# HGRN step reordered, GLA squares moved beside the scan, first x in four loads, last stage with buffers of its own and two weight slots

## The chip, the cores and the metric

One Trainium2 chip, all 8 NeuronCores, each with one sequence of 2048 tokens and 16 of the 128 single-token samples; the cores exchange nothing. The metric is the device time of one execution in microseconds (us), that of the slowest core.

## The reference, cut to what matters

```python
h = x @ w_in                     # gq gk gv gr ga | hq hf hi hr | mg_a mg_b
# branch A (GLA, 4 heads, dk 128, dv 256)
log_alpha = log_sigmoid(ga @ w_gate_lr + b_gate_lr) / 16
o_a, s_gla  = chunked_gated_linear(gq * dk**-0.5, gk, gv, log_alpha, s_gla)
p_a = (rmsnorm(o_a) * g_a * silu(gr)) @ w_br_gla
# branch B (HGRN2, 8 heads, 128 x 128)
f = lb + (1 - lb) * sigmoid(hf)
o_b, s_hgrn = chunked_gated_linear(silu(hq), (1 - lb) * sigmoid(-hf), hi, log(f), s_hgrn)
p_b = (rmsnorm(o_b) * g_b * silu(hr)) @ w_br_hgrn
y = (sigmoid(mg_a) * p_a + sigmoid(mg_b) * p_b) @ w_out
out = layernorm(2**0.25 * x + y) * ln_g + ln_b
```

The prompt starts from zero states, the samples from stored ones, and all new states are outputs. D is 1024; matmuls take bf16, states and sums are f32.

## The kernel before, in words

Five engine programs are written out by hand and meet at semaphores. PE has the matmuls, ACT the functions (with a table load wherever the function set changes), DVE and POOL (GpSimd) the elementwise work, SP most of the DMAs; POOL issues the loads that cast f32 to bf16 (x, weights). Each engine takes its list in order, so a wait holds up all that is behind it.

**Steps.** 32 steps s, each 512 tokens (block b = s % 4) of one unit u = s // 4: units 0 to 3 are a GLA head each (s 0 to 15), units 4 to 7 two HGRN heads each (s 16 to 31). A step projects its block (`pe_fm`, L625: "q", "k", "r" or "f", "q", "r"; `pe_v`, L637), makes the decay (ACT ln, DVE scan L1218, ACT exp to `Eb` and `g`), QI and keT, and leaves the recurrence to the next step, which calls the step before it p: scores (`pe_mm1`, L651), state update (`pe_update`, L667, from `kd`, the transpose of keT that SP does by DMA in `sp_keys`, L333), state (`dve_state`, L1212), its copy (`pool_conv`, L482), output (`pe_output`, L682 and L687), squares (ACT, L995 for GLA, L1000 for HGRN), their sum over channels on PE (`pe_ssq`, L695, L699), 1/rms (`act_rstd`, L1009, L1012), the product with the gate on POOL (`pool_t1`, L458) and onT on DVE (`dve_on`, L1229). Four PSUM banks R go round in a ring: a fifth result waits for the reader of the first (`pe_bank`). O and X hold outputs and updates.

**GLA step.** In ACT's list the gate of step s+1 (exp, ln, wait for the scan, exp L989, exp L990) stands ahead of the squares of p (L995); PE has `pe_ssq` last in its step. The small matmul of the samples' keys (L754) stands ahead of the second half of v.

**HGRN step.** PE: f, f, scores, q, update, r, output, r, output, v, v, ssq. ACT: tanh of f, silu of q and r, squares, table, ln (L914), exp, rstd, table. POOL: QI (L421) and then t1. One of 32 groups of 4 sample states goes along with each step from s = 2 (`pe_outer` L773, `dve_update` L1291, `pool_copy` L501, SP's load and store of S0, rows `krow` and `vrow`).

**Start.** POOL issues wga, wlr, the first x block whole, three weight parts, x of the samples (xs), x blocks 1 to 3, then its constants. PE starts at the first x block.

**Merge.** 40 items (dc, b), 4 x 8 matmuls each (L841): two gates and two branch products of 128 output channels over 413 tokens; ACT tanh (L1084), DVE two products (L1344, L1348), POOL the sum to mT (L435). The first ten alternate dc 0 and 1; dc 2 begins at item 10. The weights of one dc are a slot of wu; there are four slots, and `pool_fw` refills one behind the last item of its dc. The rest of step 31 (scores to onT) is woven into items 0 to 5 by number.

**Last stage.** 17 tiles of 128 tokens (the last has 16), 16 matmuls each (L857). DVE adds x (`xt`, 8 buffers that load, are worked on in place and store; SP reloads one when its store has landed, `sp_x`, L356, L357) and sums (L1359), nm = -mean, ACT squares (L940), ln, exp, x * r + shift (L956), DVE times lng (L1383), POOL plus lnb (L453), SP stores.

```python
    def act_squares(e, p):                       # L993
        e.wait_ge(o_done.s, o_done.at(p.s, 1))
        e.activation(out=sqr, in_=O[:], func=AF.Square)
    def pe_bank(e, key, reader, *tag):           # L513
        n = len(ring)
        if n >= 4:
            before, before_tag = ring[n - 4]
            e.wait_ge(before.s, before.at(*before_tag))
```

Of the kernel before, what the change touches and what calls it, by code (L numbers as in the profile page):

```python
# [11 lines left out]
D = 1024  # L12
T = 2048
# [76 lines left out]
def build_program(known):  # L90
# [128 lines left out]
    ld_x = [sig(f"ld_x{b}") for b in range(5)]  # L219
    ld_w = [[sig(f"ld_w{i}_{j}") for j in range(4)] for i in range(2)]  # L220
# [39 lines left out]
    def sp_program(e):  # L260
        e.dma_start(out=negb[:], in_=bgl_d).then_inc(ld_c.s, ld_c.up(by=16))
        e.dma_start(out=lbp[:], in_=lbp_d).then_inc(ld_lbp.s, ld_lbp.up(by=16))
        e.dma_start(out=gcol[:], in_=ng_d).then_inc(ld_gc.s, ld_gc.up(by=16))

        e.wait_ge(fill_done.s, fill_done.at("v", 0, 0))
        for k in range(2):
            sp_load(e, k)
        for s in range(34):
            if s < 16:
                sp_keys(e, steps[s], 0)  # L270
            if s == 1:
                sp_rows(e, 0)
            k = s - 2
            if k < 0:
# [29 lines left out]
        e.wait_ge(f1_done.s, f1_done.at(last_of[5], 3))  # L304
        for ti in range(4):
            sp_x(e, ti)
        e.wait_ge(f1_done.s, f1_done.at(len(items) - 1, 3))
        for ti in range(4, 7):
            sp_x(e, ti)
        for ti in range(ntile):  # L310
            if ti + 7 < ntile:
                sp_x(e, ti + 7)
            r0 = ti * 128
            m = min(128, TT - r0)
            e.wait_ge(y_pool.s, y_pool.at(ti))
            e.dma_start(out=y_d[r0:r0 + m, :], in_=xt[ti % 8][0:m, :]).then_inc(
                st_y[ti % 8].s, st_y[ti % 8].up(ti, by=16))
        for i in range(8):
            e.wait_ge(st_y[i].s, st_y[i].at(ntile - 1 - (ntile - 1 - i) % 8))

    def sp_keys(e, st, h):
# [4 lines left out]
        last = s - 2 if s < 17 else s - 1  # L326
        if last >= 0 and s < 17 and not (s == 16 and h == 1):
            e.wait_ge(u_done.s, u_done.at(last, 0, 3))
        elif s == 16:
            e.wait_ge(u_done.s, u_done.at(15, 0, 3))  # L330
        elif s > 16:
            e.wait_ge(u_done.s, u_done.at(last, h, 3))
# [19 lines left out]
    def sp_x(e, ti):  # L352
        r0 = ti * 128
        m = min(128, TT - r0)
        if ti >= 8:
            e.wait_ge(st_y[ti % 8].s, st_y[ti % 8].at(ti - 8))  # L356
        e.dma_start(out=xt[ti % 8][0:m, :], in_=xtok_d[r0:r0 + m, :]).then_inc(  # L357
            ld_xt[ti % 8].s, ld_xt[ti % 8].up(ti, by=16))


    def pool_program(e):
        e.dma_start(out=wga[:].rearrange("p c t -> p (c t)"), in_=wga_d).then_inc(ld_wga.s, ld_wga.up(by=16))
        e.dma_start(out=wlr[:], in_=wlr_d).then_inc(ld_wlr.s, ld_wlr.up(by=16))
        e.dma_start(out=xT[:, :, 0:BLK], in_=xb_d[0].rearrange("p (c t) -> p c t", c=8)).then_inc(
# [1110 lines left out]
```

## Time and profile before

| | us |
|---|---|
| median of 3 runs (lowest, highest) | 944.87 (944.57, 945.05) |
| profiled execution | 942.47 |
| its span, first to last instruction, slowest core | 940.9 |
| spans of the 8 cores | 928.9 to 940.9 |
| PE busy | 823.0 (87%) |
| DVE, ACT, POOL busy | 489.2, 466.8, 367.2 |

The span lies 1.6 us under the profiled execution's own time. PE's busy time is modelled from pipelined matmuls; the other engines' is measured. Times in the rows count from the start of the span of core 6, the slowest.

### The profile page before, as it was taken

Reading aid. Unit: us, or ns where it says so; the run is one execution under the profiler, and the core shown is the slowest. Engines: PE = TensorE matmul, PEld = TensorE weight load, DVE = VectorE, ACT = ScalarE, POOL = GpSimd, SP = SyncE. Lnnn points to the kernel's source line nnn. Section 1 sums busy time; section 2 is a strip of 40 time slices with the busy share of each in tenths; the row PEclk is TensorE's granted clock in tenths of the full one; section 3 lists DMA queues with packets and bytes.
Section 4 is the critical chain, followed back from the end, with each engine's and each line's share of the span. In section 5 each row is a group of like instructions: output and inputs, shape, how many; then the busy total and the mean of one; then the engine's idle time right before and its main releaser. Section 6 shows DMA issues by size and latency. Waiting matters only on the chain.

```text
span 940.9 us, 17777 instructions; the slowest of 8 cores (928.9 to 940.9 us)
## 1 busy us (share of the span) xinstructions
PE 823.0 (87%) x5661; PEld 474.4 (50%) x5716; DVE 489.2 (52%) x954; ACT 466.8 (50%) x752; POOL 367.2 (39%) x365
## 2 busy tenths in 40 slices
PE   3778998988989988988988998778999999999981
PEld 1445554655656545655555565444555555554430
DVE  1235565657664767677667676742222111223864
ACT  2445555564555776676776676624211111113864
POOL 4023433433434554544654544542122211111654
PEclk9999999999999999999999999987999999999996
DMA  9962532622644342632543443260153600202555
GB/s 116 169 95 74 124 102 74 129 96 64 141 100 105 94 114 59 129 79 80 135 87 78 102 117 70 75 134 23 46 91 58 110 13 1 90 1 90 157 179 207
DMA packets 53177, 89.57 MB, mean 95 GB/s; under 512 B 30448, under 2 KB 35776, under 8 KB 51936
## 3 DMA queue, kind: packets, MB, share of 16 engines
q1 hardware_dynamic: 42384, 59.00, 21.2%
q0 software_dynamic: 10704, 29.44, 19.7%
q8 instruction: 49, 0.80, 0.4%
q14 instruction: 40, 0.33, 0.1%
HBM read 85.18 MB, written 26.28 MB: 118 GB/s over the span
## 4 chain that ended last, share of the span: by engine, by line
PE 65%; DMA 10%; ACT 8%; issue 7%; DVE 6%; POOL 1%; SPq 1%; POOLq 0%; ACTq 0%; DVEq 0%
PE R L841 23%; PE R L625 23%; PE R L637 8%; DMA y<-xt 5%; DMA kd<-keT 2%; DMA xT<-xs 2%; DVE g L1218 2%; PE X L667 2%; ACT L883 1%; PE R L651 1%; PE O L682 1%; DVE P L1212 1%; PE R L742 1%; DVE S L1291 1%; ACT rst L1009 1%
## 5 line engine op out<-in xcount | busy, mean ns | idle before, releaser
L625 PE MATMUL R<-xT,wu 128*128 128x512 bf16 x1263 | 303.5, 386 | 1.3 <-issue 0.6
L625 PEld LDWEIGHTS R<-xT,wu 128*128 128x128 bf16 x1280 | 123.0, 99 | 134.3 <-issue 8.8
L841 PE MATMUL R<-xT,wu 128*128 128x413 bf16 (+1 forms) x640 | 124.6, 349 | 6.3 <-DVE m L1344 4.0
L637 PE MATMUL R<-wu,xT 128*128 128x256 bf16 x1024 | 120.4, 273 | 1.4
L841 PE MATMUL R<-onT,wu 128*128 128x413 bf16 (+1 forms) x640 | 119.8, 340 | 0.0
L482 POOL TENSOR_TENSOR Sbf<-P,EbL 128x512 bf16<-128x512 f32 x64 | 65.7, 1036 | 133.1 <-DVE P L1212 133.1
L435 POOL TENSOR_TENSOR mT<-m,thb 128x413 bf16<-128x413 f32 (+1 forms) x40 | 42.2, 1056 | 173.8 <-DVE thb L1348 173.8
L637 PEld LDWEIGHTS R<-wu,xT 128*128 128x128 bf16 x1024 | 96.7, 98 | 16.7 <-issue 5.4
L458 POOL TENSOR_TENSOR G<-G,rst 128x512 f32<-128x512 f32 x64 | 79.9, 1269 | 49.5 <-ACT rst L1012 47.9
L1344 DVE SCALAR_TENSOR_TENSOR m<-tha,R 128x413 f32<-128x413 bf16 (+1 forms) x40 | 23.4, 585 | 140.5 <-PE R L841 136.8
L970 ACT ACTIVATE G<-R 128x512 f32<-128x512 f32 x64 | 38.2, 597 | 111.3 <-PE R L625 69.9
L841 PEld LDWEIGHTS R<-xT,wu 128*128 128x128 bf16 x640 | 63.6, 100 | 58.8 <-issue 12.3
L1084 ACT ACTIVATE tha<-R 128x413 bf16<-128x413 f32 (+1 forms) x40 | 20.6, 516 | 145.3 <-PE R L841 145.1
L841 PEld LDWEIGHTS R<-onT,wu 128*128 128x128 bf16 x640 | 62.9, 98 | 50.5 <-issue 1.8
L1218 DVE TENSOR_TENSOR_SCAN g<-msk,g 128x512 f32<-128x512 bf16 x48 | 64.6, 1345 | 39.7 <-ACT g L983 36.1
L1212 DVE SCALAR_TENSOR_TENSOR P<-P,EbL,X 128x128 f32<-128x128 f32 (+1 forms) x180 | 69.9, 390 | 22.3 <-PE X L667 5.6
L1291 DVE SCALAR_TENSOR_TENSOR S<-S,s_e,R 128x128 f32<-128x128 f32 (+1 forms) x192 | 61.0, 387 | 39.3 <-PE R L773 29.3
L473 POOL COPY EbL<-Eb 128x4 f32<-128x4 f32 x48 | 25.9, 540 | 109.3 <-ACT Eb L989 77.9
L501 POOL CAST S0b<-S 128x1024 bf16<-128x1024 f32 x32 | 33.2, 1036 | 64.2 <-DVE S L1291 60.1
L1229 DVE SCALAR_TENSOR_TENSOR onT<-O,gcol,G 128x512 bf16<-128x512 f32 x64 | 46.5, 744 | 18.2 <-POOL G L458 18.0
L453 POOL TENSOR_TENSOR xt<-xt,lnb 128x1024 f32<-128x1024 f32 (+1 forms) x17 | 40.0, 2353 | 37.9 <-DVE rs L1376 36.7
L1223 DVE CAST vbf<-R 128x512 bf16<-128x512 f32 x64 | 43.0, 677 | 18.7 <-PE R L637 18.2
(142 smaller groups left out, 1121.8 us busy)
## 6 DMA issues: line engine op xcount, KB each, us to landing
S<-s SPq DMA_DIRECT2D x32, 512.0 KB, 4.1
s<-S SPq DMA_DIRECT2D x32, 512.0 KB, 2.7
wu<-wh POOLq DMA_DIRECT2D x16, 512.0 KB, 6.6
wu<-fw POOLq DMA_DIRECT2D x8, 1024.0 KB, 9.4
xt<-xtok SPq DMA_DIRECT2D x16, 512.0 KB, 4.3
y<-xt SPq DMA_DIRECT2D x16, 512.0 KB, 5.0
wu<-wg POOLq DMA_DIRECT2D x12, 512.0 KB, 12.3
xT<-xb POOLq DMA_DIRECT2D x4, 1024.0 KB, 31.2
```

The costliest lines, as they stand in the source:

```text
L435: e.tensor_tensor(mT[:, dc, t0:t0 + n], m1[k % 2][:, 0:n], thb[k % 2][:, 0:n], op=ALU.add).then_inc(mt_pool.s, mt_pool.up(k))
L453: e.tensor_tensor(x[0:m, :], x[0:m, :], lnb[0:m, :], op=ALU.add).then_inc(y_pool.s, y_pool.up(ti))
L458: e.tensor_tensor(G[p.w2][:, j, :], G[p.w2][:, j, :], rst[:, 0 if p.gla else j, :], op=ALU.mult).then_inc(t1_pool.s, t1_pool.up(p.s, j))
L482: e.tensor_tensor(Sbf[p.w2][:, :, vs], P[:, :, vs], ebl[:].unsqueeze(2).broadcast_to([128, 4, 128]), op=ALU.mult).then_inc(conv_pool.s, co ...
L625: mm = e.matmul(bank, lhsT=wu[st.slot][:, col:col + 128], rhs=xT[:, c, st.t0:st.t0 + BLK], start=(c == 0), stop=(c == 7))
L637: mm = e.matmul(bank[:, j * 256:(j + 1) * 256], lhsT=xT[:, c, t0:t0 + 128], rhs=wu[st.slot][:, st.wv + c * 256:st.wv + (c + 1) * 256], sta ...
L841: mm = e.matmul(bank[:, 0:n], lhsT=w[:, w0 + c * 128:w0 + (c + 1) * 128], rhs=rhs, start=(c == 0), stop=(c == 7))
L1212: e.scalar_tensor_tensor(P[:, c, vs], P[:, (c + 3) % 4, vs], decay, add, op0=ALU.mult, op1=ALU.add).then_inc(st_dve.s, st_dve.up(p.s, h, c))
L1218: e.tensor_tensor_scan(g[i][:], msk[:].rearrange("p c t -> p (c t)"), g[i][:], 0.0, op0=ALU.mult, op1=ALU.add).then_inc(scan_dve.s, scan_d ...
L1223: e.tensor_copy(vbf[st.w2][:, 2 * i:2 * i + 2, :].rearrange("p c t -> p (c t)"), bank_of["v", st.s, i]).then_inc(v_dve.s, v_dve.up(st.s, i))
L1229: e.scalar_tensor_tensor(onT[:, vc, p.t0:p.t0 + BLK], O[:, j * 512:(j + 1) * 512], gcol[:, vc:vc + 1], G[p.w2][:, j, :], op0=ALU.mult, op1 ...
L1291: up = e.scalar_tensor_tensor(S[:, n, lo:lo + w], S[:, n, lo:lo + w], s_e[u % 2][:, h, q:q + 1], bank[:, j * 256 + lo:j * 256 + lo + w], o ...
```

## The change

In six places; the cut diff follows.

- **Start:** the first x block comes in four DMAs of two channel groups each, ahead of all else on POOL; wga, wlr and xs come over SP as f32 (in `fin` and `P`) and DVE casts them; x blocks 1 to 3 are issued after POOL's constants. PE runs matmuls on a zeroed tile while it waits. Step 1 has scores and update of step 0 ahead of its own projections. SP's first two S0 loads come after the transpose of step 1.
- **GLA step:** the squares of p stand between ln and the scan wait of the next gate; `pe_late` moves behind the second half of v.
- **HGRN step:** PE: f, f, scores, ssq of the step before p, v, scores, v, q, updates, q, r, outer, r, outputs. ACT: tanh, ln of rstd(s-2), ln, exp of rstd(s-2), exps, table, silus of q and r, squares. DVE: scans before states. POOL: t1(s-2), EbL, conv, QI. So rms and gate product of a step lie two steps behind it.
- **Merge:** `pool_fw` has two slots, both in wu[0]; rstd of step 31 moves from item 2 to 4, its t1 to 5, its onT to 6.
- **Last stage:** 17 x buffers in wu and onT, 6 result buffers yt. DVE makes (x + nm) * lng into yt, ACT scales it by r, POOL adds lnb.
- **SP:** in HGRN steps the transposes come ahead of the S0 store, but for s % 4 == 1; x tiles 0 to 3 wait for step 31's "r", 4 and 5 for dc 6, the rest for the last item.

```diff
     def pool_program(e):
-        e.dma_start(out=wga[:]..., in_=wga_d)
-        e.dma_start(out=wlr[:], in_=wlr_d)
-        e.dma_start(out=xT[:, :, 0:BLK], in_=xb_d[0]...)
+        for j in range(4):
+            e.dma_start(out=xT[:, 2 * j:2 * j + 2, 0:BLK], in_=xb_d[0, :, j * 1024:(j + 1) * 1024]...)
...
-            if k in last_of and items[k][0] < 4:
+            if k in last_of and dc < 6:
                 e.wait_ge(f1_done.s, f1_done.at(k, 3))
-                pool_fw(e, items[k][0] + 4)
+                pool_fw(e, dc + 2)
...
     def pool_fw(e, dc):
-        i = dc % 4
-        e.dma_start(out=wu[i // 2][:, (i % 2) * 4096:(i % 2 + 1) * 4096], in_=fw_d[dc])
+        i = dc % 2
+        e.dma_start(out=wu[0][:, i * 4096:(i + 1) * 4096], in_=fw_d[dc])
...
     def pe_program(e):
+        pe_zeros(e, 14)
...
     def pe_gla(e, st, p):
+        if s == 1:
+            pe_mm1(e, p, 0)
+            pe_update(e, p, 0)
+            e.wait_ge(ld_x[1].s, ld_x[1].at())
+            pe_ga(e, 1)
...
     def pe_hgrn(e, st, p):
         pe_fm(e, st, "f", 0)
         pe_fm(e, st, "f", 1)
         pe_mm1(e, p, 0)
-        pe_fm(e, st, "q", 0)
+        if s > 16:
+            pe_ssq(e, steps[s - 2])
+        pe_v(e, st, 0)
         if p.nh == 2:
             pe_mm1(e, p, 1)
+        if s % 4 == 3:
+            pe_sample_ssq(e, (s - 7) // 4)
+        pe_v(e, st, 1)
         pe_early(e, s)
-        pe_update(e, p, 0)
+        pe_fm(e, st, "q", 0)
+        for h in range(p.nh):
+            pe_update(e, p, h)
         pe_fm(e, st, "q", 1)
...
         pe_fm(e, st, "r", 0)
-        pe_output(e, p, 0)
+        pe_mid(e, s)
         pe_fm(e, st, "r", 1)
...
+        pe_late(e, s)
+        for h in range(p.nh):
+            pe_output(e, p, h)
...
     def act_gla_gate(e, st, p):
         e.activation(out=g[i][:], in_=g[i][:], func=AF.Ln, ...)
+        if p is not None:
+            act_squares(e, p)
         e.wait_ge(scan_dve.s, scan_dve.at(s, 0))
...
             (DVE, HGRN step)
-                dve_on(e, pp, 0)
+                dve_v(e, st, 0)
                 if p.nh == 2:
                     dve_masked(e, p, 1)
+                dve_scan(e, st, 0)
+                dve_v(e, st, 1)
+                dve_scan(e, st, 1)
                 dve_early(e, s)
-                for h in range(p.nh):
-                    dve_state(e, p, h)
...
+                for h in range(2):
+                    if h < p.nh:
+                        dve_state(e, p, h)
+                    dve_on(e, pp, h)
...
     (last stage)
-            e.activation(out=x, in_=x, func=AF.Identity, scale=r[0:m, 0:1], bias=r[0:m, 1:2])
+            e.wait_ge(ln_dve.s, ln_dve.at(ti, "g"))
+            e.activation(out=y, in_=y, func=AF.Copy, scale=r[0:m, :])
...
+            if ti >= 6:
+                e.wait_ge(st_y[ti % 6].s, st_y[ti % 6].at(ti - 6))
+            e.scalar_tensor_tensor(y, x, nm, lng, op0=ALU.add, op1=ALU.mult)
```

## Rows read from the trace of the kernel before

**Rows 1.** Busy time by stage: start, GLA, HGRN, merge begin, merge rest, last stage
```profile
core 6: us, PE busy (x) PEld busy (x) DVE busy (x) ACT busy (x) POOL busy (x), PEclk, DMA share, GB/s
0.00:63.30 63.30, 35.50 (x227) 18.76 (x230) 13.73 (x30) 21.51 (x33) 13.98 (x30) 0.97 1.01 139
63.30:288.90 225.60, 201.99 (x1554) 125.09 (x1567) 138.21 (x264) 126.74 (x203) 87.05 (x96) 0.98 0.39 97
288.90:608.40 319.50, 290.69 (x2262) 173.33 (x2292) 222.52 (x456) 211.79 (x332) 166.15 (x161) 0.99 0.40 94
608.40:655.30 46.90, 34.10 (x203) 18.62 (x205) 19.12 (x45) 15.92 (x23) 18.38 (x19) 0.82 0.41 87
655.30:857.20 201.90, 201.85 (x1155) 112.54 (x1153) 43.45 (x76) 40.13 (x76) 40.63 (x41) 1.00 0.22 48
857.20:940.90 83.70, 58.86 (x266) 26.06 (x270) 52.21 (x86) 50.70 (x86) 41.05 (x18) 0.89 0.54 178
```

**Rows 2.** Waits, PE, 63 to 285 us: total us, times, longest us
```profile
PE X L695 <- ACT sqr L995: 15.1, 8, 2.2
PE R L754 <- DVE s_kb L1259: 5.7, 3, 1.9
```

**Rows 3.** Timeline, one GLA step: start us, us; in brackets the idle time before
```profile
224.72 1.00 ACT L995 ACTIVATE sqr<-O 128x1024 bf16<-128x1024 f32 x1
...
226.08 0.38 PE L695 MATMUL X<-sqr,ones_g 128*128 128x512 bf16 x1 [2.16 <-ACT sqr L995]
```

**Rows 4.** Busy time, one round of four HGRN steps, columns as in rows 1
```profile
387.20:466.80 79.60, 72.17 (x571) 43.23 (x578) 57.09 (x119) 53.89 (x84) 43.02 (x43) 1.00 0.42 97
```

**Rows 5.** Groups by form, 289 to 608 us: busy us, mean ns of one
```profile
L458 POOL TENSOR_TENSOR G<-G,rst 128x512 f32<-128x512 f32 x32 | 39.9, 1268 | 5.9 <-ACT rst L1012 4.3
...
L914 ACT ACTIVATE g<-th,c,nc 128x512 f32<-128x512 f32 x32 | 24.3, 806 | 0.2
...
L930 ACT ACT_TABLE_LOAD x16 | 20.5, 1283 | 0.3
...
L1009 ACT ACTIVATE rst<-X,eps_t 128x1024 f32<-128x1024 f32 x14 | 15.3, 1094 | 0.0
```

**Rows 6.** Timeline, one HGRN step: POOL, the two scans, the two projections of f
```profile
422.82 1.04 POOL L501 CAST S0b<-S 128x1024 bf16<-128x1024 f32 x1 [3.62 <-DVE S L1291]
423.14 1.80 DVE L1218 TENSOR_TENSOR_SCAN g<-msk,g 128x512 f32<-128x512 bf16 x1 [0.51 <-ACT g L914]
...
425.44 1.21 DVE L1218 TENSOR_TENSOR_SCAN g<-msk,g 128x512 f32<-128x512 bf16 x1
...
424.93 3.62 PE L625 MATMUL R<-xT,wu 128*128 128x512 bf16 x16
```

**Rows 7.** Timeline of PE at the start, and landing times of L333 (first 80 us)
```profile
15.22 3.56 PE L592 MATMUL R<-xT,wga 128*16 128x512 bf16 x8 [15.22 <-DMA xT<-xb]
...
49.54 1.01 PE L667 MATMUL X<-vbf,kd 128*128 128x256 bf16 x4 [4.33 <-DMA kd<-keT]
...
DMA to landing us min/median/max: 2.4/15.5/16.3
```

**Rows 8.** Waits, PE, 612 to 660 us
```profile
PE R L841 <- DVE m L1344: 4.0, 1, 4.0
PE R L651 <- DVE keT L1164: 3.7, 1, 3.7
PE R L773 <- DMA vrow<-s_v: 2.8, 1, 2.8
```

**Rows 9.** Line L468, the eight loads of merge weights: issue to landing
```profile
DMA to landing us min/median/max: 8.3/9.4/16.4
```

**Rows 10.** Last stage: DVE's product with lng, POOL's sum, the last tile's squares
```profile
893.32 2.09 DVE L1383 TENSOR_TENSOR xt<-xt,lng 128x1024 f32<-128x1024 f32 x1
...
905.89 1.23 DVE L1383 TENSOR_TENSOR xt<-xt,lng 128x1024 f32<-128x1024 f32 x1
...
L453 POOL TENSOR_TENSOR xt<-xt,lnb x17: 2327/2356/2371, 870.4 to 934.7; 128x1024 f32<-128x1024 f32 x16, 16x1024 f32<-16x1024 f32 x1
...
926.03 1.15 ACT L940 ACTIVATE sqj<-xt,nm 16x1024 bf16<-16x1024 f32 x1 [0.47 <-DVE nm L1362]
```

More of the change, by code:

```diff
@@ L270, in sp_program @@
                 sp_keys(e, steps[s], 0)
+            elif s < 32 and s % 4 != 1:
+                for h in range(2):
+                    sp_keys(e, steps[s], h)
             if s == 1:
+                for k in range(2):
+                    sp_load(e, k)
                 sp_rows(e, 0)
@@ L280, in sp_program @@
                 st_S0[sl].s, st_S0[sl].up(k, by=16))
+            if 16 <= s < 32 and s % 4 == 1:
+                for h in range(2):
+                    sp_keys(e, steps[s], h)
             if k + 1 < 32:
@@ L315, in sp_program @@
             e.wait_ge(y_pool.s, y_pool.at(ti))
[L316 to L319, printed above, removed]
+            e.dma_start(out=y_d[r0:r0 + m, :], in_=yt[ti % 6][0:m, :]).then_inc(
+                st_y[ti % 6].s, st_y[ti % 6].up(ti, by=16))
+        for i in range(6):
+            e.wait_ge(st_y[i].s, st_y[i].at(ntile - 1 - (ntile - 1 - i) % 6))
     def sp_keys(e, st, h):
@@ L385, in pool_program @@
         e.memset(msk[:, :, 0:1], 0.0).then_inc(const_pool.s, const_pool.up("msk"))
+        for b in range(1, 4):
+            e.dma_start(out=xT[:, :, b * BLK:(b + 1) * BLK],
+                        in_=xb_d[b].rearrange("p (c t) -> p c t", c=8)).then_inc(ld_x[b].s, ld_x[b].up(by=16))
         pool_ebl(e, steps[0], 0)
@@ L514, in pe_program @@
     def pe_program(e):
-        e.wait_ge(ld_x[0].s, ld_x[0].at())
-        e.wait_ge(ld_wga.s, ld_wga.at())
-        pe_ga(e, 0)
-        e.wait_ge(ld_wlr.s, ld_wlr.at())
+        e.wait_ge(const_dve.s, const_dve.at("zero"))
+        pe_zeros(e, 14)
+        bank = pe_bank(e, ("ga", 0), ga_act, 0)
+        e.wait_ge(const_dve.s, const_dve.at("wga"))
+        for c in range(8):
+            if c % 2 == 0:
+                e.wait_ge(ld_x0[c // 2].s, ld_x0[c // 2].at())
+            mm = e.matmul(bank[0:16, :], lhsT=wga[:, c, :], rhs=xT[:, c, 0:BLK], start=(c == 0), stop=(c == 7))
+            if c % 2 == 1 and c < 7:
+                pe_zeros(e, 8)
+        mm.then_inc(fill_done.s, fill_done.up("ga", 0))
+        e.wait_ge(const_dve.s, const_dve.at("wlr"))
         pe_a(e, steps[0])
+        pe_zeros(e, 8)
         e.wait_ge(const_pool.s, const_pool.at("oh"))
@@ L530, in pe_program, with pe_zeros @@
         pe_final(e)
+    def pe_zeros(e, n):
+        for _ in range(n):
+            e.matmul(X[:, 0:512], lhsT=ATb[0][:, 0, :], rhs=ATb[0][:].rearrange("p c t -> p (c t)"), start=True,
+                     stop=True)
     def pe_gla(e, st, p):
         s = st.s
+        if s == 1:
[3 more added lines that the diff above has]
+            pe_ga(e, 1)
         pe_fm(e, st, "q", 0)
-        if p is not None:
+        if s == 1:
+            pe_a(e, st)
+        elif p is not None:
             pe_mm1(e, p, 0)
+        pe_fm(e, st, "k", 0)
         pe_early(e, s)
-        pe_fm(e, st, "k", 0)
         if st.u == 0 and 0 < st.b < 3:
@@ L1249, in dve_small @@
     def dve_small(e, s):
+        if s % 4 == 3 and s >= 7:
+            dve_sample_on(e, (s - 7) // 4)
         if s % 4 != 1:
@@ L1323, in dve_merge @@
         dve_masked(e, p, 1)
-        dve_readout(e, 29)
         for h in range(2):
             dve_state(e, p, h)
-            dve_on(e, steps[30], h)
+        dve_readout(e, 29)
+        for j in range(2):
+            dve_on(e, steps[30], j)
         dve_update(e, 30)
```

288 lines of the change are left out of this document (139 added, 149 removed).

## The prediction

> **What bounds it now.** I read the busy time by stage first, then PE's waits in each stage, then single steps in the timeline. In [rows 1] PE is the bound nearly throughout: the merge behind its first four items runs without a gap (201.85 us busy of 201.9), so what can be won lies in the other stages, as the idle time of PE: 27.8 us at the start, 23.6 in GLA, 28.8 in HGRN, 12.8 where the merge begins (at a mean clock of 0.82), 24.8 in the last stage. Busy time there is modelled and holds some waiting itself, so it can be less than these plus what a slow clock cost. The rest asks of each gap what ends it, and what is late next.
>
> **Start (63.3 us).** PE begins at 15.2 us with eight matmuls in 3.56 us [rows 7], 0.43 each, twice the 0.22 that a matmul of 512 columns takes at full rate (16 in 3.5 us, [rows 6]). With the x block in four pieces and PE kept running, only two matmuls at full rate stand behind the last piece: 3.1 us less. wga and wlr leave POOL's queue ahead of x; I estimate 1 us for that. What is past them on SP, six small loads, lies ahead of anything SP owes. x of the samples no longer comes in tiny packets through POOL; I count 1 us. Then the transpose of step 0: PE found it 4.3 us late [rows 7], having idled already, and restarted slow. Its landing took 2.4 to 16.3 us in this stretch, in company with the x loads and, ahead of it on SP, 1 MB of S0. S0 goes behind it, the x loads stay. It is issued at about 22 and first needed at about 31, so at 2.4 us it costs nothing and at 16.3 us some 7; I take no more than 1, as one of its two companions is gone. Doing the update ahead of the projections also lets PE find x blocks 1 and 2 landed. Sum: 3 + 1 + 1 + 7 (the wait, the slow restart, the wait for x2 ahead of it) = 12 gained, between 5 (slow transpose) and 15.
>
> **GLA (225.6 us).** One step shows the loop [rows 3]: the squares start at 224.7 behind the second exp, and PE, done with v, idles 2.2 us for them. Their input is ready before: the outputs end near 222. Behind ln they lie beside the scan, which takes 1.2 us [rows 6] against their 1.0, so the exps that follow don't move, and PE arrives at ssq some tenths after the squares. That takes 15.1 us of waits away, and the keys of the samples behind v most of 5.7 [rows 2]. What is late next: rstd now follows the exps (it starts 0.4 us later relative to PE, with t1 and onT behind it), and the v banks still wait for the silus, some 0.3 us a step; in the steps with keys about 0.5. The clock (0.98) returns some of its 2%. I take 20, between 13 (the named waits shrink by two thirds) and 25 (idle gone, clock full).
>
> **HGRN (319.5 us).** A steady round takes 79.6 us with PE busy 72.2 [rows 4], 7.4 idle, at scores that wait for the step's own gate and at keys. The new order covers these: keT and QI have both f projections (3.5 us, [rows 6]) before the scores; outputs go last. But it makes one serial chain in ACT's list out of what lay apart: tanh of f, table, ln of rstd(s-2), two lns, exp of rstd, exps, table, silus of q; and r and the outer product now need banks that those silus free. Counted from the start of f: tanh done at 4.3; table (1.28) and rstd ln (1.09) to 6.8; the lns (0.81 each, [rows 5]) to 8.2, rstd exp (as its ln) to 9.2. DVE's first scan follows the first ln, 7.6 to 8.8; a cast of v, 0.6; the second scan could start at 9.3. There POOL gets its two gate products (1.27 each) at 9.3 as well.
>
> The row that bears on this: a scan next to a POOL cast took 1.80 us, not 1.21, and ended 1.1 us after the cast's end [rows 6]; it waited for it whole. The Trainium skill, SBUF — State Buffer, Who interferes with whom, says why: a DVE instruction with two inputs in SBUF and a GpSimd instruction that reads SBUF exclude each other, and the one that starts first holds the port to its end. By that rule the move of t1 beside the scans costs up to one product a step, 16 x 1.27 = 20 us; without it, nothing.
>
> If the scan goes first, it ends at 10.5, exp and its partner 1.2, table and its warm-up 1.5, two silus 1.2: 14.5. PE comes to the outer product and r when all of its step but these, the r (1.7) and outputs (0.9) is done, at about 14 to 14.4 of 17. So PE waits 0.25; if POOL goes first, 1.5. The two start within 0.1 us of each other, so I take 0.8, and in one step in four 1 us more, where the samples' exps stand in the chain: 16 x 0.8 + 4 = 17. The idle time of 28.8 plus 2 of clock (0.99), plus 4 of PE's busy time that is modelled waiting, less 17, is 18. Bounds: 8 (1.5 a step) and 27 (0.25). Nothing is paid for the wait of QI for the outputs, now at the step's end: it is 1.3 us of POOL, and 3.5 us of f cover it. Transposes ahead of the S0 store delay that by 2.6 us with two steps of slack.
>
> **Merge begins (46.9 us).** Named waits: keT 3.7, rows of the samples' v 2.8, the product m 4.0 [rows 8], one more of 2.3 that is not shown, and a mean clock of 0.82, which is 36% of 46.9 us at half rate, so 8.5 us. keT becomes QI, about 1.2; m, held up by onT of step 31, goes, as rstd, t1, onT move to items 4, 5, 6, where mT is not due for them; the rows follow an outer product that no longer trails. The tanh of item 0 now waits for QI and rstd(30), 8 us behind step 31: 2 us. Of 3.7 + 2.8 + 4.0 + 2.3 + 8.5 = 21.3, less 1.2 + 2 + 1.7 of clock = 16, I take 15 (8 to 18).
>
> **Two slots.** Dc 2 needs the slot of dc 0, whose last item is 8, and begins at item 10. One item lasts 201.9 / 36 = 5.6 us [rows 1]. The refill starts when DVE and POOL have done with item 8, some 2 us, and lands in 8.3 to 16.4, median 9.4 [rows 9]: PE stands 2 + 9.4 - 5.6 = 5.8 us, then restarts slow, 1.5: 7 lost, between 4.5 and 13. The four slots hid this. Later slots have a whole dc (28 us) of cover.
>
> **Last stage (83.7 us).** PE has 58.9 us of work [rows 1]; reloads behind stores stretch that at the end. With all tiles loaded ahead the next limit is DVE with POOL: the product took 2.09 us, not 1.23, as it waited for POOL's sum of 2.36 [rows 10]; product and sum in turn take 3.55 a tile, PE 3.46. ACT's list (square 1.34, two small, scale 1.24, with gaps 3.4) fits; its new wait for the product holds up the next tile's square, 0.1 us early. The ten loads behind the last item are 5.2 MB: at full DMA share (178 / 0.54 = 330 GB/s, [rows 1]) 16 us, ahead of the first store; tile 6 needs a result buffer 24 us in. So 3.5 + 16 x 3.55 = 60.3 to the last DVE sum, then 12.3: before, 14.9 us passed from the last square to the end [rows 10], now 3.3 of waiting and 2.1 of product drop out, but a sum of POOL may stand in the way, and DVE's 1.6 come ahead. 83.7 - 72.6 = 11, from 0 to 14.
>
> **Sum.** 12 + 20 + 18 + 15 - 7 + 11 = 69. Against the profiled execution: span 940.9 - 69 = 871.9, plus 1.6 around it 873.5; the median of the runs shown stands 2.4 above that execution (944.87 against 942.47), so 876.
>
> **Rivals.** (a) POOL takes the port first in every HGRN step and the chain grows: no gain there, 876 + 18 = 894. For: the starts tie. Against: POOL's two products leave a slot between them, so it costs one, not two. Chance 0.13. (b) In the last stage the sum of a tile is ready just before the next product (scale ends 1.5 us after a product, the next product is due 1.5 us after it too); if POOL wins each time, a tile costs 1.5 + 2.36 + 1.1 = 4.9, and 16 x 1.35 = 22 more: 898. Against: a table load sets ACT back on tile 0, so that sums start a tile late. Chance 0.09. By the same rule of the skill the loser waits whole. (c) The squares don't do what they are moved for: outputs end too near to ln, ssq is still late, 876 + 20 = 896. Chance 0.06. (d) Slower than before: the short new wait in every HGRN step keeps PE's clock at its lower level. In the merge's first 47 us waits of 2 to 4 us went with a mean of 0.82. One us of half clock costs half a us, so 140 us of the 500 in GLA and HGRN at half rate use up all 69: 947 at a mean of 0.86 there, and slower beyond. Against: waits of 1 to 2 us in every step before left 0.98 and 0.99 [rows 1]. Chance 0.03. My forecast has 0.69.
>
> **How the numbers follow.** 876 is the sum of the likeliest. Terms at their bounds together give 850 to 920; that all fall one way is unlikely, and (a) to (c) end at 894 to 898, so 860 to 901 leaves out less than 2 in 10. 0.2% (1.9 us) is about what a measurement can tell from no change. Faster: forecast and (a) to (c), 0.97 less 0.02 for more than one of them together with slow transposes; same 0.01; slower 0.04.
>
> **What would show it.** Right: step 2 begins near 51; L695 without waits, GLA steps of 13.9 to 15.9; HGRN rounds near 75, with short waits at L773 and the r projection released by ACT's silu; a gap of 5 to 6 us at item 10, released by the load; z of the last stage every 3.5 us without a wait on x. Wrong: a second scan of over 2 us in each HGRN step, tiles at 4.9, a gap at L667 in step 1, a clock under 0.95 in HGRN.

## The result, and the profile after

The changed kernel takes 904.18 us (median), the kernel before takes 944.72 in the same comparison: a ratio of 0.9564, 95% interval 0.9544 to 0.9584. That is faster, by some 40 us and not by the 69 of the forecast, and the 904 lies behind the upper end of the range (901). Comparisons leave out executions in which the cores of one die ran at a lower clock than the others; where too few are left, there is no interval.

The profiled execution took 906.95 us, its span on core 0, the slowest, is 904.7. Its busy time by stage answers to [rows 1] (same columns; start, GLA, HGRN, the whole merge, last stage):

```profile
0.00:56.10 56.10, 46.07 (x272) 22.39 (x276) 14.60 (x33) 21.02 (x33) 13.84 (x29) 0.97 1.06 150
56.10:256.40 200.30, 196.59 (x1554) 123.76 (x1567) 134.74 (x265) 126.94 (x204) 87.19 (x97) 1.00 0.47 112
256.40:575.50 319.10, 289.82 (x2261) 175.65 (x2290) 228.85 (x451) 211.70 (x336) 156.45 (x163) 0.97 0.40 93
575.50:819.30 243.80, 233.14 (x1356) 129.79 (x1360) 62.01 (x126) 52.87 (x95) 57.76 (x59) 0.98 0.28 63
819.30:904.70 85.40, 59.50 (x266) 25.81 (x270) 66.08 (x69) 50.09 (x86) 44.20 (x18) 0.93 0.45 162
```

| stage | before | after | change | forecast |
|---|---|---|---|---|
| start | 63.3 | 56.1 | -7.2 | -12 |
| GLA | 225.6 | 200.3 | -25.3 | -20 |
| HGRN | 319.5 | 319.1 | -0.4 | -18 |
| merge | 248.8 | 243.8 | -5.0 | -15 + 7 |
| last stage | 83.7 | 85.4 | +1.7 | -11 |

The changes add up to 36.2 us, the medians differ by 40.5: the profiled execution before lies 2.3 us under its median, the one after 2.8 over.

Two stages carry the miss. HGRN, where every step was rewritten, gave nothing on the slowest cores, and the last stage became longer.

**GLA.** PE's waits in this stage, as in [rows 2]: the 15.1 us on the squares are gone, and so are the keys of the samples.

```profile
PE R L773 <- ACT G L1010: 0.7, 3, 0.2
PE X L726 <- issue: 0.6, 4, 0.2
```

**HGRN.** PE's waits between 256 and 576 us:

```profile
PE R L804 <- ACT sq L962: 17.7, 14, 2.1
PE R L656 <- DVE S L1354: 5.0, 3, 1.7
PE R L656 <- issue: 1.3, 5, 0.3
PE R L799 <- ACT sq L962: 1.3, 1, 1.3
```

PE stands at the outer product of the samples until ACT's silu of q frees a bank, in 15 of 16 steps: some 1.0 us in ten of them, 1.3 in two, and 2.1 in three, one in each later round of four steps. The timeline of one step shows why that silu is late:

```profile
464.50 1.22 DVE L1279 TENSOR_TENSOR_SCAN g<-msk,g 128x512 f32<-128x512 bf16 x1 [0.21 <-ACT g L943]
...
466.20 3.42 POOL L469 TENSOR_TENSOR G<-G,rst 128x512 f32<-128x512 f32 x2 [5.46 <-ACT rst L1063]
466.22 2.32 DVE L1279 TENSOR_TENSOR_SCAN g<-msk,g 128x512 f32<-128x512 bf16 x1
...
468.64 0.63 ACT L952 ACTIVATE Eb<-g 128x512 f32<-128x512 f32 x1 [1.46 <-DVE g L1279]
...
469.90 1.28 ACT L958 ACT_TABLE_LOAD   x1
...
471.31 1.06 ACT L962 ACTIVATE sq<-R 128x512 f32<-128x512 f32 x2
...
472.03 0.38 PE L804 MATMUL R<-vrow,krow 1*128 1x128 bf16 x4 [1.01 <-ACT sq L962]
```

POOL's gate product starts 0.02 us ahead of the second scan. The scan takes 2.32 us where the first took 1.22, the two products 3.42 where two alone take 2.5 (1.27 each in [rows 5]). Exp, table, silus and PE follow 1.1 us late. Step 16 has no gate product, and its second scan took 1.22 us; in step 17 the product started 0.45 us ahead, and the scan took 1.90; in the other 14 steps POOL was ahead by 0.02 or 0.03 us, and the scan took 2.32 or 2.33. The second scans of the other seven cores show the same lengths. The groups by form say it in one row, beside 1.22 us for an undisturbed scan:

```profile
L1279 DVE TENSOR_TENSOR_SCAN g<-msk,g 128x512 f32<-128x512 bf16 x32 | 55.3, 1727 | 3.8 <-ACT g L943 3.7
```

To the waits comes the clock, 0.97 in this stage against 0.99 [rows 1].

**Start.** PE's timeline, to be read against [rows 7]:

```profile
14.29 1.90 PE L555 MATMUL X<-ATb 128*128 128x512 bf16 x8
16.12 0.60 PE L534 MATMUL R<-xT,wga 128*16 128x512 bf16 x2
...
17.85 1.90 PE L555 MATMUL X<-ATb 128*128 128x512 bf16 x7
19.58 5.34 PE L656 MATMUL R<-xT,wu 128*128 128x512 bf16 x24
...
35.27 0.91 PE L698 MATMUL X<-vbf,kd 128*128 128x256 bf16 x4 [2.23 <-DMA kd<-keT]
36.11 3.22 PE L623 MATMUL R<-xT,wga 128*16 128x512 bf16 x8
```

The last of four pieces of x is used at 16.1 us; the whole block was used at 15.2 before. That piece landed at 14.5, but eight of the matmuls on the zeroed tile (L555) stand ahead of its use, and another eight ahead of the first projection, which starts where it did. The transpose is still waited for, 2.2 us instead of 4.3, with a slow restart behind it (3.22 us for eight matmuls).

**Merge.** PE's timeline around item 10:

```profile
640.18 2.95 PE L874 MATMUL R<-onT,wu 128*128 128x412 bf16 x16
648.69 5.18 PE L874 MATMUL R<-xT,wu 128*128 128x413 bf16 x16 [5.56 <-DMA wu<-fw]
```

PE stands 5.56 us for the weights of dc 2, and the sixteen matmuls behind that take 5.18 us instead of 2.95.

**Last stage.** DVE's products and POOL's sums from tile 2 to tile 8, to be read against [rows 10]:

```profile
835.11 1.28 DVE L1435 SCALAR_TENSOR_TENSOR yt<-xt,nm,lng 128x1024 f32<-128x1024 f32 x1
835.24 12.30 POOL L464 TENSOR_TENSOR yt<-yt,lnb 128x1024 f32<-128x1024 f32 x4 [0.44 <-ACT yt L996]
...
845.26 3.37 DVE L1435 SCALAR_TENSOR_TENSOR yt<-xt,nm,lng 128x1024 f32<-128x1024 f32 x1 [0.18 <-DVE nm L1429]
850.02 2.35 POOL L464 TENSOR_TENSOR yt<-yt,lnb 128x1024 f32<-128x1024 f32 x1 [2.47 <-ACT yt L996]
850.29 3.17 DVE L1435 SCALAR_TENSOR_TENSOR yt<-xt,nm,lng 128x1024 f32<-128x1024 f32 x1 [0.18 <-DVE nm L1429]
854.84 2.35 POOL L464 TENSOR_TENSOR yt<-yt,lnb 128x1024 f32<-128x1024 f32 x1 [2.47 <-ACT yt L996]
855.11 3.17 DVE L1435 SCALAR_TENSOR_TENSOR yt<-xt,nm,lng 128x1024 f32<-128x1024 f32 x1 [0.18 <-DVE nm L1429]
```

Up to tile 5 products come at PE's pace, some 3.45 us apart, and product and sum alternate. A product of 1.28 and a sum of 2.35 make 3.63, a little more than that pace, so the sums of tiles 2 to 5 follow each other without a gap (the 12.30 us, waits for products in them), and that of tile 5 starts 0.05 us ahead of the product of tile 6. From there each product waits for a sum; from tile 7 on the sum starts 0.27 us ahead of it, ACT's scale waits for the product and the next sum for the scale: a closed round of 4.82 us. Eleven products in a row, to the last, took 3.15 to 3.37 us, and on the other seven cores it is the same eleven. PE, which needs 3.45 us a tile, waits.

### The profile page after: what moved, and what is told of

Same layout as the page of the kernel before. It is cut to its first block, busy times and chain, and to the rows that moved or that the text cites. A ratio compares the mean times of both kernels' runs of the same rounds, so it can differ in the third digit from the quotient of the medians.

```text
span 904.7 us, 17880 instructions; the slowest of 8 cores (896.7 to 904.7 us)
## 1 busy us (share of the span) xinstructions
PE 825.1 (91%) x5706; PEld 477.4 (53%) x5762; DVE 506.3 (56%) x941; ACT 462.6 (51%) x752; POOL 359.4 (40%) x365
## 4 chain that ended last, share of the span: by engine, by line
PE 72%; DVE 11%; issue 7%; ACT 5%; DMA 3%; DVEq 0%; POOLq 0%; POOL 0%; ACTq 0%; SPq 0%
PE R L874 24%; PE R L656 23%; PE R L668 11%; DVE yt L1435 4%; DVE P L1273 2%; PE O L713 2%; PE O L890 2%; PE X L698 1%; ACT yt L996 1%; PE O L718 1%; DMA kd<-keT 1%; PE X L890 1%; DMA wu<-fw 1%; PE R L682 1%; DMA xT<-xb 1%
## 5 line engine op out<-in xcount | busy, mean ns | idle before, releaser
L656 PE MATMUL R<-xT,wu 128*128 128x512 bf16 x1248 | 292.8, 384 | 10.8 <-DVE S L1354 5.0
L656 PEld LDWEIGHTS R<-xT,wu 128*128 128x128 bf16 x1280 | 121.6, 99 | 144.8 <-issue 18.9
L469 POOL TENSOR_TENSOR G<-G,rst 128x512 f32<-128x512 f32 x64 | 93.7, 1482 | 96.8 <-ACT rst L1063 96.8
L874 PE MATMUL R<-xT,wu 128*128 128x413 bf16 (+1 forms) x640 | 122.6, 345 | 8.0 <-DMA wu<-fw 5.6
L1279 DVE TENSOR_TENSOR_SCAN g<-msk,g 128x512 f32<-128x512 bf16 x48 | 74.9, 1559 | 37.3 <-ACT g L1023 33.5
L874 PEld LDWEIGHTS R<-xT,wu 128*128 128x128 bf16 x640 | 63.0, 99 | 60.3 <-issue 13.3
L1253 DVE TENSOR_TENSOR ATb<-R,U 128x512 bf16<-128x512 f32 x48 | 32.8, 684 | 54.3 <-PE R L682 54.3
L464 POOL TENSOR_TENSOR yt<-yt,lnb 128x1024 f32<-128x1024 f32 (+1 forms) x17 | 43.1, 2544 | 36.5 <-ACT yt L996 36.5
L428 POOL TENSOR_TENSOR QI<-sq,Eb 128x512 bf16<-128x512 f32 x32 | 39.9, 1266 | 42.6 <-PE O L718 37.0
```

The costliest lines, as they stand in the source:

```text
L464: e.tensor_tensor(y[0:m, :], y[0:m, :], lnb[0:m, :], op=ALU.add).then_inc(y_pool.s, y_pool.up(ti))
L469: e.tensor_tensor(G[p.w2][:, j, :], G[p.w2][:, j, :], rst[:, 0 if p.gla else j, :], op=ALU.mult).then_inc(t1_pool.s, t1_pool.up(p.s, j))
L656: mm = e.matmul(bank, lhsT=wu[st.slot][:, col:col + 128], rhs=xT[:, c, st.t0:st.t0 + BLK], start=(c == 0), stop=(c == 7))
L874: mm = e.matmul(bank[:, 0:n], lhsT=w[:, w0 + c * 128:w0 + (c + 1) * 128], rhs=rhs, start=(c == 0), stop=(c == 7))
L1279: e.tensor_tensor_scan(g[i][:], msk[:].rearrange("p c t -> p (c t)"), g[i][:], 0.0, op0=ALU.mult, op1=ALU.add).then_inc(scan_dve.s, scan_d ...
```

## The experiments

Theory: two losses of one kind, POOL taking the port just ahead of DVE, in HGRN and in the last stage; a refill with too little cover at item 10; small products of the samples in DVE's list; and a start in which x was not what PE waited for. "HGRN" below counts from the first f projection of step 16 to the first scores of step 31: 323.2 us before, 320.3 after. Stages are those of each run's slowest core, which need not be typical: the mean of the eight cores is 322.1 before and 317.4 after. Some expectations name up to 2.2 us more for the same stretch (322.5, 242.6), counted otherwise.

**1. The scan first.** POOL waits for the second scan:

```diff
                 if s > 16:
+                    e.wait_ge(scan_dve.s, scan_dve.at(s, 1))
                     pool_t1(e, steps[s - 2])
```

> Edit: in every HGRN step POOL's two gate products wait for the step's second scan. Theory (port): in the changed kernel the second scan takes 2.3 us, not 1.2, because the first gate product started just ahead of it; both exps, the table and the silus behind it come 1.1 us late, and PE pays at the outer product. Then the second scan is back at 1.2 to 1.3 us in every step, the waits of PE on the silu of q (17.7 us in 14 steps) fall to under 8 us, and HGRN takes 305 to 312 us instead of 320.3; the whole comes to 0.940 to 0.947 of the kernel before (0.9564 for the changed kernel). Rival (ACT's list): the chain of functions is too long whatever the scan does, so the scan shortens but PE's waits stay over 13 us and HGRN stays within 3 us of 320. Rival (next in line): the gate products end 1.2 us later, the state products and keT behind them too, and PE waits for those instead; HGRN is 320 or longer.

One of its steps, timeline:

```profile
451.09 1.22 DVE L1280 TENSOR_TENSOR_SCAN g<-msk,g 128x512 f32<-128x512 bf16 x1 [0.20 <-ACT g L944]
...
452.81 1.21 DVE L1280 TENSOR_TENSOR_SCAN g<-msk,g 128x512 f32<-128x512 bf16 x1
...
454.23 2.50 POOL L470 TENSOR_TENSOR G<-G,rst 128x512 f32<-128x512 f32 x2 [6.83 <-DVE g L1280]
...
457.22 0.67 PE L805 MATMUL R<-vrow,krow 1*128 1x128 bf16 x8
```

and its HGRN, busy time and PE's waits:

```profile
257.20:552.80 295.60, 280.90 (x2261) 172.62 (x2290) 213.62 (x451) 211.18 (x336) 141.96 (x163) 1.00 0.45 100
```

```profile
PE R L657 <- DVE S L1355: 5.0, 3, 1.7
PE R L805 <- ACT sq L963: 3.3, 4, 1.0
```

Every second scan is back at 1.21 or 1.22 us, the outer product runs in one piece, and the wait for the silu falls from 17.7 us to 3.3. HGRN takes 296.8 us, 23.5 less, more than expected: PE's idle time in the stage falls from 29.3 us to 14.7, and its busy time by 8.9 more, as the clock, 0.97 before the edit, is now 1.00 (by an estimate 0.03 x 319 = 9.6 us). In the mean of the eight cores it is 20.2 less (297.2). The two runs that count took 883.05 and 883.67 us, beside 943.56 to 947.16 for the kernel before. That POOL's product just ahead of the scan makes silus and PE late is shown by this; and PE waits nowhere for the later gate products.

**2. Sum and product in turn.** Last stage, POOL:

```diff
             e.wait_ge(norm_act.s, norm_act.at(ti, "x"))
+            if ti + 1 < ntile:
+                e.wait_ge(ln_dve.s, ln_dve.at(ti + 1, "g"))
```

> Edit: in the last stage POOL's sum of a tile waits for DVE's product of the next tile. Theory (port): from tile 6 on the sum (2.35 us) starts 0.2 to 0.3 us ahead of the next product, which then takes 3.2 us, not 1.3, and the period is 4.82 us for 11 tiles. With product and sum in turn the product is at 1.1 to 1.3 us in all tiles, the period is 3.5 to 3.75, and the last stage takes 71 to 75 us instead of 85.4: 0.942 to 0.947 of the kernel before. Rival (the loop through the engines): the product is not the limit but one link of a round from product over scale and sum to store and result buffer; then the product shortens but a wait of the same length shows elsewhere, the period stays over 4.4 and the stage over 80 us.

A stretch of POOL's timeline, and two of DVE's products:

```profile
841.85 2.37 POOL L466 TENSOR_TENSOR yt<-yt,lnb 128x1024 f32<-128x1024 f32 x1 [1.23 <-ACT rs L993]
845.44 2.37 POOL L466 TENSOR_TENSOR yt<-yt,lnb 128x1024 f32<-128x1024 f32 x1 [1.23 <-DVE yt L1437]
```

```profile
843.39 1.91 DVE L1437 SCALAR_TENSOR_TENSOR yt<-xt,nm,lng 128x1024 f32<-128x1024 f32 x1 [0.18 <-DVE nm L1431]
846.95 1.94 DVE L1437 SCALAR_TENSOR_TENSOR yt<-xt,nm,lng 128x1024 f32<-128x1024 f32 x1 [0.18 <-DVE nm L1431]
```

The period is 3.59 us, the stage 72.6 instead of 85.4, the ratio 0.9425 (0.9404 to 0.9445). The product is at 1.9 us, not at the 1.3 expected, as the sum ahead of it still ends 0.8 us into it; product and sum alone now set the round, as the period says.

**3. One item more of cover.**

```diff
-    ... [(0, 3), (1, 3), (0, 4), (1, 4)]
+    ... [(0, 3), (0, 4), (1, 3), (1, 4)]
-                    elif k == 8 and i == 2:
+                    elif k == 7 and i == 2:
                         e.wait_ge(son_dve.s, son_dve.at(7, 1))
```

> Edit: the first ten merge items end with the two last items of dc 0 and then those of dc 1, so that the slot of dc 0 is free one item earlier (behind item 7). Theory (cover): PE stood 5.6 us at item 10 because the refill of the slot (9 us) had only one item of cover; with two items it is covered, the wait falls to 0.5 us or less, the half clock behind it goes with it, and the merge takes 234 to 237 us instead of 242.6: 0.947 to 0.951 of the kernel before. Rival (the load is slow by its own company): the load starts 5.6 us earlier but then lies beside the last state transfers and takes 13 us or more; PE still waits 3 us or more there and the merge is over 239 us.

PE's waits in the merge, the longest:

```profile
PE R L874 <- DVE S L1354: 2.2, 2, 1.4
PE R L682 <- POOL QI L428: 1.2, 1, 1.2
```

None of PE's waits is for weights any more. From the first column of the merge to the last stage it takes 230.9 us, 9.5 less than the 240.4 of the changed kernel (both counted alike), and the ratio is 0.9484 (0.9464 to 0.9505). The load of 9.0 us is the same; only its cover grew.

**4. Samples behind their states.** In DVE's list `dve_small` follows `dve_mid` where s % 4 = 3.

```diff
-                dve_small(e, s)
+                if s % 4 != 3:
+                    dve_small(e, s)
                 dve_mid(e, s)
+                if s % 4 == 3:
+                    dve_small(e, s)
```

> Edit: in the HGRN steps with b = 3 DVE's four small products of the samples' outputs stand behind the update of the sample states, not ahead of it. Theory: in these steps the small products wait 1 to 2.4 us for POOL (QI), the update is late, and the next step's second f projection waits for its bank: 5.0 us in 3 waits of up to 1.7, with a half clock behind some. These waits go and HGRN shrinks by 3 to 8 us, to 312 to 317; the whole by 0.3% to 0.8% to 0.948 to 0.953 of the kernel before. Rival: another reader of the same ring of banks is due at the same time, the waits move to it, and HGRN stays within 2 us of 320.

HGRN takes 313.8 us, 6.5 less (in the mean of eight cores 312.4, 5.0 less), the ratio is 0.9533 (0.9509 to 0.9557), and the wait of 5.0 us for the sample states is no longer among PE's waits, where the 17.7 us at the outer product stand unchanged. This loss and that of the scan are separate, then.

**5. The outer product behind the second r projection, the port conflict left in.**

```diff
-        pe_mid(e, s)
         pe_fm(e, st, "r", 1)
+        pe_mid(e, s)
```

> Edit: the port conflict of the scans is left as the change made it; only PE's outer product of the samples moves behind the second r projection in every HGRN step. Theory (one exit): the late silus cost PE nothing but the wait at the outer product; with a projection of 1.7 us put ahead of it those waits (17.7 us in 14 steps of the changed kernel) fall to under 4 us though the second scan still takes 2.3 us, the half-clock stretches behind them become fewer, and HGRN is 300 to 310 us, not 322.5: 0.937 to 0.946 of the kernel before. Rival (many exits): everything behind the late exps (keT, QI, squares, state updates) is late too, PE's waits move to the next step's f projections and scores, and HGRN is over 315.

PE's waits in HGRN, and the scans of this run:

```profile
PE R L785 <- DVE s_kb L1328: 6.6, 4, 1.6
PE O L713 <- POOL Sbf L493: 2.8, 7, 0.5
PE R L682 <- DVE S L1354: 2.3, 3, 0.8
PE R L804 <- ACT sq L962: 2.2, 3, 0.8
```

```profile
L1279 DVE TENSOR_TENSOR_SCAN g<-msk,g 128x512 f32<-128x512 bf16 x32 | 55.0, 1719 | 3.1 <-ACT g L943 3.1
```

The scans are as slow as in the changed kernel, and HGRN takes 308.4 us all the same; the ratio is 0.9438 (0.9381 to 0.9494). So the late silu cost PE mainly at that one place. But not there alone: keys, state copies and sample states are now waited for, 12 us together, and the clock stays at 0.97. Taking the cause away was worth more (23.5 us, 20.2 in the mean of eight cores) than moving its exit (11.9, 12.6 in the mean).

**6. The four together, and with the outer product moved.**

> Edit: the four edits of the runs before together (gate products behind the second scan, sum in turn with the product, dc 0 ended one item earlier, samples' outputs behind the update of their states). Theory: the four losses lie in different places, so the gains add: 23 us in HGRN from the scan, 13 in the last stage, 8 to 10 in the merge, and 5 in HGRN from the samples, for 50 us against the changed kernel's span of 904.7: a span of 851 to 858, 0.901 to 0.908 of the kernel before. Rival: they overlap (half-clock stretches that one edit removed are counted twice, and PE, done earlier, meets loads of the merge weights that have not landed); then the ratio is over 0.912.

Span 856.8 us, ratio 0.9068 (0.9032 to 0.9104): the gains add. Its HGRN is 294.4 us (256.1 to the first scores at 550.5) and 291.8 in the mean of eight cores, 25.6 less than the changed kernel's, where runs 1 and 4 gave 20.2 and 5.0; its last stage is 72.9. The slowest core waits 3.2 us for transposes in HGRN, the others 1.1 or less, which is why it lies above the mean.

> Edit: the four, and in every HGRN step PE's outer product of the samples stands behind the second r projection, not ahead of it. Theory: with the scan first 4.7 us of waits for a silu of q remain at the outer product in 8 steps; 1.7 us more ahead of it covers them, HGRN gets 3 to 6 us shorter than with the four alone, and the ratio is 0.3% to 0.7% lower. Rival: the states of the samples are updated 1.7 us later, so the next step's f projections or scores wait for their banks and rows, and HGRN is the same or longer than with the four.

The ratio is 0.9068 (0.904 to 0.9097), the same. The silu is waited for no longer, but the samples' keys are, 6.2 us, on the slowest core with a half-clock stretch behind one of these waits. On the slowest cores HGRN is shorter by 4.6 us (289.8), in the mean of eight by 1.5 (290.3), less than the theory's 3 to 6; most of the 4.6 is the transposes of the run before. The slowest core also has a slow-clock stretch where the merge begins and a start 2.5 us later, and the runs show no difference.

> Edit: the four edits, and the outer product behind the second r projection but in the steps with the samples' keys (s % 4 = 1), where it stays ahead. Theory: with the outer product behind r in all steps the samples' keys came right behind it and waited 6.2 us for DVE in four steps, one of them with a half clock behind it; keeping those steps as they were leaves 0.8 us of that, and HGRN takes 284 to 289 us, against 295.0 with the four alone and 290.5 with the outer product behind r everywhere: 0.898 to 0.905 of the kernel before. Rival: the waits for a silu of q at the outer product, 3.3 us, were in just these four steps; then HGRN stays at 290 to 295.

```diff
-        pe_mid(e, s)
+        if s % 4 == 1:
+            pe_mid(e, s)
         pe_fm(e, st, "r", 1)
+        if s % 4 != 1:
+            pe_mid(e, s)
```

HGRN takes 289.9 us (288.7 in the mean of eight), the ratio is 0.9035 (0.8963 to 0.9107). The waits for keys are back at 0.8, those for silus at 3.1 in three steps: the rival is right that they were in just those steps. Little more came, and of the three versions none can be told from the others by the runs; each is 5% under the changed kernel.

**7. GLA squares alone, on the kernel before.** `act_squares` moves between ln and the wait for the scan; the keys stay.

```diff
             gate_act.s, gate_act.up(s, 0, "ln"))
+        if p is not None:
+            act_squares(e, p)
         e.wait_ge(scan_dve.s, scan_dve.at(s, 0))
```

> Edit on the kernel before: only the squares of the step before move to between ln and the wait for the scan in the GLA gate; the samples' keys stay ahead of the second half of v. Theory: the 15.1 us that PE waits for squares go and little else changes, so GLA takes 207 to 213 us instead of 225.6, and the whole 0.980 to 0.987; of the 25.3 us that GLA gained in the changed kernel the keys then carry the other 7 to 10. Rival 1: the squares carry all of it, GLA is at 200 to 205. Rival 2: the squares gain nothing alone, since PE then waits for the exps of the next gate instead; GLA is over 218.

PE's waits in GLA:

```profile
PE R L754 <- DVE s_kb L1262: 5.7, 3, 1.9
PE R L625 <- DVE QI L1178: 2.3, 3, 0.8
PE O L682 <- POOL Sbf L482: 0.8, 2, 0.4
```

The waits for squares are gone, GLA takes 212.6 us, 12.9 less, the ratio is 0.9852 (0.9806 to 0.9899). The other 12.4 us of the changed kernel came with the rest of that step: 8.8 us of waits are here that are not there, and the clock is 0.99 here, 1.00 there. Which of the smaller moves carries how much of them wasn't tried, so that part of GLA's gain has no cause shown.

**8. Three on the start.** Single cores differ by several us here, so these are means over the eight cores of the profiled execution. The first projection begins at 19.44 before, 19.64 after; step 2 at 62.8 and 55.3.

> Edit: POOL issues x blocks 2 and 3 only when the transpose of step 0 has landed. Theory (company): that transpose takes 9 to 11 us because 2 MB of x lie in the same DMA engines; without them it lands in under 5 us, the wait of 2.2 us at the first update goes, with the half clock behind it, and step 2 begins 3 to 5 us earlier than 56.1. Rival (the queue of weights and block 1 is enough): the transpose lands no sooner, x block 2 comes later than PE wants it, and step 2 begins at 56 or later.

On the slowest core the transpose lands 8.8 us after its issue instead of 10.9, and the first update doesn't wait for it; then PE waits 5.6 us for x block 2:

```profile
PE R L625 <- DMA xT<-xb: 5.6, 1, 5.6
```

Step 2 begins at 56.4, the ratio is 0.9574 (0.9536 to 0.9612). On the cores where the landing is recorded the transpose takes 6.6 to 9.5 us instead of 10.0 to 11.1, so these two loads cost it some 3 us; on two cores the update still waits for it, up to 0.8 us, and on five PE waits 2.6 us or more for x block 2. Nothing was to be had in this way.

```diff
         pe_a(e, steps[0])
-        pe_zeros(e, 8)
```

> Edit: the last eight matmuls on the zeroed tile at the start, those between the gate matmul of step 0 and its first projection, are left out. Theory (in the way): they hold PE from 17.85 to 19.58 us while the first weights have landed; without them the first projection starts 1.3 to 1.7 us earlier, and step 2 begins that much earlier, at 54.4 to 55. Rival (cover): the weights land at about 19.5, PE waits for them instead and its clock falls; step 2 begins at 56 or later.

```profile
17.83 0.37 PE L630 MATMUL R<-gaT,wlr 16*128 16x512 bf16 x1 [0.83 <-ACT gaT L1001]
19.16 5.34 PE L655 MATMUL R<-xT,wu 128*128 128x512 bf16 x24 [0.96 <-DMA wu<-wg]
```

Between the two: the first projection begins at 18.90 on average, 0.7 earlier, and now waits 0.6 to 1.3 us for weights on all eight cores. That is half of what the theory expected. Step 2 begins at 54.4; the ratio, 0.9555 (0.9507 to 0.9602), shows no difference.

The last one is that kernel with x in one load, with all zero matmuls ahead of its use (`pe_zeros(e, 38)`, one `dma_start`, one wait):

> Edit: the first x block in one load again, the matmuls on the zeroed tile all ahead of it, and the last eight left out as in the run without them. Theory (the weights' cap): PE's first projection waits for the first weights, which land at 17.7 to 19.5 us on the eight cores whatever the form of x; so it starts on average within 0.7 us of the 18.9 (mean of eight cores) of the run without the last matmuls, and step 2 begins at a mean of 54 to 55.5 (54.4 there, 55.3 in the changed kernel, 62.8 before): four loads are worth nothing. Rival (pieces count): with one load the gate matmuls start only when all of x is there, and end 1.5 us later; the first projection starts at a mean of 20 or later and step 2 at 55.8 or later.

The first projection begins at 19.35, step 2 at 55.3, the ratio is 0.956 (0.9527 to 0.9594). That is 0.45 and 0.9 us later than in the run before, which has its zero matmuls in other places too; the cores of this run differ by 4 us in the first projection, and the ratios show no difference. Four loads are worth nothing that can be seen.

## Why the prediction missed

**Right.** GLA: 25.3 us against 20, a little over the upper bound of 25. The squares lie beside the scan and no wait for them is left, as the prediction described; they carry 12.9 us (run 7), and how the rest divides stays open. The beginning of the merge: the stall at item 10 cost 5.56 us and a slow restart (5.18 for sixteen matmuls instead of 2.95), 7.8 together, against 7; that leaves 12.8 of gain for the rest, against 15. Run 3 gave back 9.5, as a slow stretch where the merge begins was missing there too. The second half of the start, where the update stands ahead of the projections: 55.3 - 19.64 instead of 62.8 - 19.44, so 7.7 less, against 7.

**HGRN, the step that failed** is the sum "The idle time of 28.8 plus 2 of clock (0.99), plus 4 of PE's busy time that is modelled waiting, less 17, is 18". It makes the wait at the outer product all the idle time that is left, and it lets 6 us of busy time come back. In the changed kernel PE idled 29.3 us (319.1 - 289.8), not 17: 19.0 at the outer product, 5.0 for sample states (run 4), which had no term, and the rest in short waits. And its busy time fell by 0.9 us, not by 6, as the clock went from 0.99 to 0.97 where it was to rise (by an estimate 0.02 x 319 = 6.4 us lost). 12.3 us more of idle time and 5.1 more of busy time are the 17.4 us between the forecast (17.8 before rounding) and the 0.4 that came.

Behind both stands the tie: "The two start within 0.1 us of each other, so I take 0.8", half-way between 0.25 and 1.5 us a step. A mean of two outcomes is none of them: POOL went first in all 15 steps that have both, and rival (a), no gain in HGRN, is what came. That the wait was 19.0 us against 17 is in part luck, as POOL's being first cost 1.0 us in a plain step and not 1.5; the 1 us more in one step in four was right. (At 1.5 a step the prediction's own terms give a gain of 6.8, not the 8 of its lower bound.) With the scan first (run 1) the stage came to 295.6 us, 23.9 less than before, near the 27 that the prediction gave for that case, by two misses that offset each other: 14.7 us idle instead of 8, and 9.8 us less of busy time instead of 6. So the order at the port decided nearly the whole gain of the stage, and some third of that went with the clock, which the price of the tie didn't hold.

**Last stage, the second step that failed:** "product and sum in turn take 3.55 a tile". That was a statement on an order that nothing in the program enforces. The rival (b) stood beside it with 4.9 us a tile, and 4.82 came, from tile 6 on; for the six tiles before, product and sum did alternate. With the order written down (run 2) the stage takes 72.6 us, which is what the prediction had, at a round of 3.59 us (1.23 + 2.36 is that too, and not the 3.55 of the text).

Both are one mechanism, and the prediction had it: the Trainium skill, SBUF — State Buffer, Who interferes with whom, says that a DVE operation with two inputs in SBUF and a GpSimd operation that reads SBUF exclude each other and that the one that begins first keeps the port to its end. The trace agrees at 0.02 us (HGRN) and at 0.27 (last stage), runs 1 and 2 by taking it away. Two of the prediction's own signs of being wrong, a second scan of over 2 us and tiles at 4.9, are what came. What the prediction got wrong is the weight: 0.13 and 0.09, as if two chance events, and a range that left out both at once. 876 with (a) and (b) is 916. As (b) did not hold for the first tiles (12.8 of its 22, run 2), that is 907; with the merge's 3 us less of gain it is some 909 (GLA's 5 more and the start's 5 less cancel). The 5 us from there to 904 are no merit of the forecast: it put the median 2.4 us above the profiled execution, and after the change it lies 2.8 us below.

**Start, a term mis-sized:** 3 us for x in pieces, 1 for wga and wlr and 1 for the samples' x were forecast, and the first projection begins no earlier (19.64 against 19.44). The last piece lands no sooner than the whole block did (at 15.1 and 14.4 us, means of eight cores), eight zero matmuls stand ahead of its use and eight ahead of the projection; and without the last eight PE meets weights for which it waits until 17.7 to 19.5 us (the run without them). The prediction counted PE's own work behind the last piece and asked neither when that piece lands nor what else the projection waits for.

Rival (c) fell, as ssq isn't waited for. Rival (d), a lower clock in every step, didn't come: 1.00 in GLA, 0.97 in HGRN; but a small part of it, 0.02 in HGRN, did.

## What to carry to other kernels

Where two engines that share a port become ready within some tenths of a us, don't price the tie at a mean: say who wins, assume that it is the same one each time, and if the long operation is the one that can wait, write the order down with a semaphore. Here two such waits were worth some 20 us (in the mean of eight cores) and 13 us of 905. Where the same mechanism can strike in two places, its rivals belong together, and the range holds both. And an earlier input is worth only what the next latest input leaves.

## What was not expected of the hardware

The clock fell behind small waits. HGRN of the changed kernel, with 26 us of waits on PE, none over 2.1 us, ran at a mean of 0.97; with 11 us (run 1) it ran at 1.00, and with 15 us, most of them in other places (run 5), at 0.97 again. In HGRN of the changed kernel the profiled core has six stretches at 1.2 GHz, some 20 us in all, and each began behind a wait of 1.0 to 2.1 us at the outer product. The waits alone don't decide it: core 5 of the same execution waited 16.9 us at the outer product and 5.0 for sample states, and had two such stretches, a mean of 0.99 and an HGRN of 314.9 us. One stretch of the slowest core, with the columns of [rows 1]:

```profile
348.00:352.00 4.00, 3.06 (x59) 2.47 (x60) 3.79 (x8) 1.56 (x4) 2.30 (x4) 0.68 0.37 113
```

So some third of what the scan's order gave back in HGRN went with the clock (8.9 us of busy time in 23.5). The scan, second by 0.02 us, lost 1.1 us to a product of 1.27, but the winner paid too: POOL's two products took 3.42 us as a pair, not 2.50, since its second then waited for the scan (2.19 us instead of 1.27).
